# A hybrid LRU and attention block on eight cores: 26 raw places for the FFN's weights, and the attention by pairs of head groups

### What does this kernel compute?

```python
def reference(x, ...):                      # x: (1, 1024, 1024) float32
    h = rms_norm(x, norm_pre_mix)
    lru_u, lru_y, q, k, v, g_lru_pre, g_attn_pre = split(h @ w_in, [1280, 1280, 1024, 256, 256, 1024, 1024])
    g_lru, g_attn = sigmoid(g_lru_pre + b_gate[:1024]), sigmoid(g_attn_pre + b_gate[1024:])
    # branch A: causal conv of width 4, input and recurrence gates from 16 blocks of 80x80, scan
    u = conv(lru_u) + conv_b
    r, i = sigmoid(blocks(u, w_rg) + b_rg), sigmoid(blocks(u, w_ig) + b_ig)
    a = exp(-8 * r * softplus(-lru_lambda))
    hid = scan(a, sqrt(1 - a ** 2) * (i * u))           # h_t = a_t h_(t-1) + b_t
    lru_out = hid * gelu(lru_y)
    # branch B: 16 heads of 64 in 4 groups (one key and value head each), chunks of 64 rows;
    # a row sees its own chunk and the one before, with ALiBi and one sink logit per head
    p = softmax([q @ k.T / 8 + alibi, sink])[..., :-1]
    attn_out = p @ v
    merged = g_lru * (lru_out @ w_lru_br) + g_attn * (attn_out @ w_attn_br)
    x = x + rms_norm(merged @ w_out, norm_post_mix)
    h = rms_norm(x, norm_pre_ffn)
    f = (silu(h @ w_ffn_gate) * (h @ w_ffn_up)) @ w_ffn_down          # 1024 -> 2816 -> 1024
    return x + rms_norm(f, norm_post_ffn)
```

### Which lines change?

The diff has two parts.

**The FFN's places.** The FFN now goes round 26 raw places: four rows of `f_raw`, eight of the twelve `x_rows` (rows 4 to 7 of `x_f` and `xl_f`), the other six rows of `f_raw`, the four of `w_raw` in the order in which they come free, and the last four `x_rows` (rows 2 and 3). Its split places are again eight, but only two of them rows of `x_hi` and `x_lo`; the other six are those of the units in front of it. Units, order and the places of everything in front of the FFN stay.

**The attention by pairs.** `scores(p)` makes two groups at once, matmul by matmul alternating between rows 0 to 63 and 64 to 127, into different banks. The value tile is stored as keys 0 to 127 and 64 to 191, each 128 rows high. `turn_probs(p)` makes 16 transposes into three banks: of the even group keys 64 to 191, of the odd group keys 0 to 127, and in the third the 64 keys that are left of each, above one another. So there are three copies and three subtractions for a pair, each of 128 rows, where there were four and four. Each pair has buffers of its own. `weigh_values(p)` makes six matmuls with 128 rows and six with 64, the latter alternating between the halves. Banks, waits and the order of work on TensorE, ScalarE and VectorE are set anew.

```diff
+X_AT = F_AT + F_RAW + len(ONCE)
+F_RING = ([F_AT + i for i in range(4)] + [X_AT + i for i in range(8)] + [F_AT + i for i in range(4, F_RAW)]
+          + last_used(FRONT_RAWS, RAW) + [X_AT + i for i in range(8, X_RAW)])
+F_ROWS, F_REST, F_OLD_B, F_X = 4, 12, 16, 18 + RAW
+F_SPLIT_RING = [SPLIT + B_SPLIT + i for i in range(X_SPLIT)] + last_used(FRONT_SPLITS, SPLIT + B_SPLIT)
...
-        pt_hl = [at(f"pt_hl{i}", [P, 2, 2, GRP * OWN], F32R, reg_hl + i * 16 * W) for i in range(2)]
+        pt = [[at(f"pt{i}_{p}", [P, 2, GRP * OWN], F32R, place) for i, place in enumerate(places)]
+              for p, places in enumerate(((reg_hl, reg_hl + 4 * W, reg_hl + 16 * W), (reg_hl + 20 * W, reg_tok, reg_q)))]
...
-        S_BANK = (0, 2, 4, 0)
+        S_BANK = (0, 2, 4, 2)
-        PT_BANK = (2, 4, 2, 4)
-        PV_BANK = (7, 6, 7, 6)
+        PT_BANK = ((0, 1, 7), (4, 5, 7))
+        PV_BANK = (6, 3, 4, 5)
...
                 elif n >= N_FFN:
-                    sync.wait_ge(*((pv_done, KV) if n < N_FFN + 4 else (unit_done, done("lru", KR - 1))))
-                    if n - N_FFN >= F_RAW - 2:
-                        sync.wait_ge(w_lo_made, SPLITS[N_FFN])
+                    turn = n - N_FFN
+                    sync.wait_ge(*((pv_done, KV) if turn < F_ROWS else
+                                   (w_lo_made, SPLITS[U["attn0", 2] + 1]) if turn < F_ROWS + 4 else
+                                   (w_lo_made, SPLITS[U["attn1", 1] + 1]) if turn < F_REST else
+                                   (unit_done, done("lru", KR - 1)) if turn < F_OLD_B else
+                                   (w_lo_made, SPLITS[N_FFN]) if turn < F_X else (unit_done, done("attn1", 3))))
+                    if F_OLD_B <= turn < F_X:
                         sync.wait_ge(unit_done, DONE[max(FULL)])
+                    elif turn >= F_X:
+                        sync.wait_ge(merged, 5)
...
-                                   (biased, KV) if ONCE[n] < ONCE_T + 3 else (pt_done, KV)))
+                                   (biased, KV) if ONCE[n] < ONCE_T + 3 else (pt_done, 3 * PAIRS)))
...
-            def scores(g):
+            def scores(p):
...
-                    last = products(ps[:, S_BANK[g] + a // 2, (a % 2) * KW:(a % 2 + 1) * KW],
-                                    q_hi[r, c[0], c[1]], q_lo[r, c[0], c[1]], k_hi[r, p, :], k_lo[r, p, :], True, True)
+                    for i, (q, k) in enumerate(((q_hi, k_hi), (q_lo, k_hi), (q_hi, k_lo))):
+                        for g in (2 * p, 2 * p + 1):
+                            r = group_rows(g)
+                            last = mm(ps[:, S_BANK[g] + a // 2, (a % 2) * KW:(a % 2 + 1) * KW], q[r, c, o], k[r, p, :],
+                                      start=(i == 0), stop=(i == 2))
...
-            def turn_probs(g):
+            def turn_probs(p):
+                even, odd, rest = PT_BANK[p]
+                pe.wait_ge(probed, 2 * (p + 1))
+                if p == 0:
+                    pe.wait_ge(biased, 2)
+                    pe.wait_ge(dve_out, 4)
+                else:
+                    pe.wait_ge(biased, KV)
+                for g, bank, first in ((2 * p, even, CH), (2 * p + 1, odd, 0)):
+                    for a in range(GRP):
+                        last = nc.tensor.transpose(ps[:, bank, a * OWN:(a + 1) * OWN], prob(g, a)[:, first:first + P], eye[:])
+                    last.then_inc(pt_done, 1)
+                if p:
+                    pe.wait_ge(pt_lo_made, 3)
...
+                    nc.tensor.transpose(ps[:, rest, a * OWN:(a + 1) * OWN], prob(2 * p + 1, a)[:, CH:KEYS], eye[:])
...
-            def weigh_values(g):
+            def weigh_values(p):
+                pe.wait_ge(pt_lo_made, 3 * (p + 1))
+                if p == 0:
+                    pe.wait_ge(dve_out, 5)
+                    pe.wait_ge(lru_made, 1)
...
             for i in range(2):
                 own_unit("y2", i)
-            scores(1)
             pe.wait_ge(dve_out, 3)
             for i in range(2):
                 own_unit("gl0", i)
-            scores(2)
+            scores(1)
             for i in range(2, 4):
                 own_unit("gl0", i)
-            scores(3)
             pe.wait_ge(act_out, 5)
             for i in range(2):
                 own_unit("ga1", i)
             turn_probs(0)
             for i in range(2, 4):
                 own_unit("ga1", i)
+            turn_y(0, 8)
             turn_probs(1)
-            turn_y(0, 8)
-            turn_probs(2)
             weigh_values(0)
             turn_y(8, 2)
-            weigh_values(1)
-            turn_probs(3)
-            weigh_values(2)
             for k in range(KR):
...
                 if k == 2:
-                    weigh_values(3)
+                    pe.wait_ge(lru_made, 2)
+                    weigh_values(1)
...
             exps(0)
-            hi_upto(U["gl0", 3] + 1)
+            exps(1)
             gate_root(KR - 1)
             own_out("y2", y_f[:, 1024:D_RNN])
             act.wait_ge(act_out, 5)
             fn(y_f[:], y_f[:], ACT.Gelu_apprx_tanh).then_inc(y_gelu, 1)
-            exps(1)
             exps(2)
+            hi_upto(U["lru", 1] + 1)
+            exps(3)
             branch_gate(0)
+            branch_gate(1)
             probs_hi(0)
...
             softmax_in(0)
             softmax_in(1)
             softmax_out(0)
+            softmax_out(1)
+            softmax_in(2)
             amplitude(KR - 1)
             recur(KR - 1)
-            softmax_in(2)
+            gate_out(2)
             softmax_in(3)
-            gate_out(2)
-            softmax_out(1)
             softmax_out(2)
+            lo_upto(U["lru", 0] + 1)
+            softmax_out(3)
+            lo_upto(U["lru", 1] + 1)
             probs_lo(0)
...
```

More of the change, by code:

```diff
@@ L151 @@
             for n in range(N_UNITS)]
-SPLIT_SLOT = [None if n in FULL else ring(SPLITS[n], SPLIT, SPLITS[N_B_SPLIT], [SPLIT] + SPLIT * [None],
-                                          SPLITS[N_FFN], [SPLIT + B_SPLIT + i for i in range(F_SPLIT)]) for n in range(N_UNITS)]
+SPLIT_SLOT = [None if n in FULL else ring(SPLITS[n], SPLIT, SPLITS[N_B_SPLIT], B_SPLIT_RING,
+                                          SPLITS[N_FFN], F_SPLIT_RING) for n in range(N_UNITS)]
 def raw_turn(n):
@@ L292, in build @@
             t[:, 4:8, 2 * OWN * i:2 * OWN * (i + 1)] for t in (x_f, xl_f) for i in range(3)]
+        x_rows = [t[:, row, :] for rows in (range(4, 8), (2, 3)) for t in (x_f, xl_f) for row in rows]
         def raw_of(n):
@@ L461, in statistics @@
                 pe.wait_ge(summed, KD - 1)
-                tiles = [(c * OWN, OWN) for c in range(W // OWN)] + [(W - KEYS, P), (W - CH, CH)]
+                tiles = [(c * OWN, OWN) for c in range(W // OWN)] + [(W - KEYS, P)]
                 for a, (t, rows) in enumerate(tiles):
@@ L574, in value_unit @@
                     k, c = 4 * i + q, slice(q * D_KV, (q + 1) * D_KV)
-                    for a, rows in enumerate((P, CH)):
-                        t = slice(W - KEYS + a * P, W - KEYS + a * P + rows)
-                        last = products(ps[0:rows, 4 + a, 0:D_KV], x_hi[:, k, t], x_lo[:, k, t],
+                    for a in range(2):
+                        t = slice(W - KEYS + a * CH, W - KEYS + a * CH + P)
+                        last = products(ps[:, 4 + a, 0:D_KV], x_hi[:, k, t], x_lo[:, k, t],
                                         hi_of(n)[:, c], lo_of(n)[:, c], k == 0, k == KD - 1)
@@ L623, in turn_probs @@
                 for a in range(GRP):
-                    c = slice(a * OWN, (a + 1) * OWN)
-                    nc.tensor.transpose(ps[:, PT_BANK[g], c], prob(g, a)[:, 0:P], eye[:])
-                    last = nc.tensor.transpose(ps[0:CH, PT_BANK[g] + 1, c], prob(g, a)[:, P:KEYS], eye[:])
+                    nc.tensor.transpose(ps[:, rest, a * OWN:(a + 1) * OWN], prob(2 * p + 1, a)[:, CH:KEYS], eye[:])
+                for a in range(GRP):
+                    last = nc.tensor.transpose(ps[0:CH, rest, a * OWN:(a + 1) * OWN], prob(2 * p, a)[:, 0:CH], eye[:])
@@ L1281, in lru_out @@
                 dve.wait_ge(h_kept, t.stop)
[L1282 removed]
+                tt(lru_f[:, t, :], h_own[:, t, :], banks(2)[:, 0:n * OWN].rearrange("p (k t) -> p k t", k=n), ALU.mult)\
                     .then_inc(lru_made, 1)
```

133 lines of the change are left out of this document (56 added, 77 removed).

### What does the profiler show before the change?

One profiled execution on the slowest core, in us unless ns is written; L12 is line 12 of the kernel. 1 busy time (PEld: TensorE's weight loads), 2 busy tenths in 40 slices (PEclk: granted clock), 3 DMA queues, 4 the chain that ended last, 5 costly groups with the idle time before them and its releaser, 6 DMA issues.

```text
span 423.3 us, 4948 instructions; the slowest of 8 cores (419.5 to 423.3 us)
## 1 busy us (share of the span) xinstructions
PE 396.4 (94%) x1798; PEld 305.7 (72%) x1798; DVE 347.9 (82%) x389; ACT 302.3 (71%) x383; POOL 21.4 (5%) x39
## 2 busy tenths in 40 slices
PE   7899999999999989999799998999989999999883
PEld 7688987778878868777456755687767887777662
DVE  1797999888797979798757798998999888978773
ACT  3994449676868494856677789695789677777653
POOL 1000010020000010003100103000000000000000
PEclk9899999999999999999999999999999999999988
DMA  7974234343533251317579999993999999999931
GB/s 190 281 236 149 76 103 135 98 102 110 161 98 102 74 163 51 124 51 213 158 214 297 333 329 309 297 314 133 253 330 339 333 322 313 339 341 337 297 137 50
DMA packets 29128, 87.74 MB, mean 207 GB/s; under 512 B 3168, under 2 KB 8288, under 8 KB 28976
## 3 DMA queue, kind: packets, MB, share of 16 engines
q1 hardware_dynamic: 27280, 80.81, 60.6%
q0 software_dynamic: 1824, 6.62, 5.6%
HBM read 84.54 MB, written 0.52 MB: 201 GB/s over the span
## 4 chain that ended last, share of the span: by engine, by line
PE 32%; DVE 24%; DMA 20%; ACT 17%; issue 6%; DVEq 0%; SPq 0%; ACTq 0%
DMA f_raw<-w_units 18%; PE ps L483 10%; DVE uc L1179 6%; PE ps L538 5%; DVE g_i L1205 4%; PE ps L540 4%; PE ps L539 4%; PE ps L550 3%; DVE x_lo L1110 3%; ACT L908 2%; DVE g_i L1194 2%; DVE uc L1197 2%; ACT g_r L903 2%; ACT g_e L893 2%; ACT g_i L908 2%
## 5 line engine op out<-in xcount | busy, mean ns | idle before, releaser
L1110 DVE TENSOR_TENSOR x_lo<-f_raw,x_hi 128x1024 fp32r<-128x1024 f32 x50 | 60.0, 1221 | 9.7 <-ACT x_hi L842 8.9
L1110 DVE TENSOR_TENSOR w_lo<-w_raw,w_hi 128x1024 fp32r<-128x1024 f32 (+1 forms) x46 | 50.6, 1103 | 16.1 <-ACT w_hi L842 16.1
L842 ACT ACTIVATE x_hi<-f_raw 128x1024 fp32r<-128x1024 f32 x50 | 51.9, 1056 | 14.5 <-DMA f_raw<-w_units 13.9
L483 PE MATMUL ps<-x_hi,w_hi 128*128 128x512 f32 x160 | 50.6, 398 | 3.2 <-DVE x_lo L1120 3.2
L842 ACT ACTIVATE w_hi<-w_raw 128x1024 fp32r<-128x1024 f32 (+1 forms) x46 | 43.1, 956 | 14.6 <-PE ps L483 5.9
L483 PE MATMUL ps<-x_hi,w_lo 128*128 128x512 f32 x160 | 50.4, 397 | 0.0
L483 PE MATMUL ps<-x_lo,w_hi 128*128 128x512 f32 x160 | 50.2, 396 | 0.0
L1179 DVE SCALAR_TENSOR_TENSOR uc<-u_raw,par,uc 128x1024 f32<-128x1024 f32 x30 | 38.5, 1285 | 3.1 <-ACT uc L868 2.4
L483 PEld LDWEIGHTS ps<-x_hi,w_hi 128*128 128x128 f32 x160 | 30.1, 190 | 10.6 <-issue 3.3
L538 PE MATMUL ps<-x_hi,h_hi 128*128 128x512 f32 x88 | 35.7, 406 | 0.8 <-DVE h_lo L1396 0.8
L483 PEld LDWEIGHTS ps<-x_lo,w_hi 128*128 128x128 f32 x160 | 30.4, 190 | 6.9
(11 more groups left out here) (232 smaller groups left out, 870.1 us busy)
## 6 DMA issues: line engine op xcount, KB each, us to landing
w_raw<-w_units SPq DMA_DIRECT2D x64, 512.0 KB, 7.0
f_raw<-w_units SPq DMA_DIRECT2D x51, 512.0 KB, 18.8
b_raw<-w_units SPq DMA_DIRECT2D x12, 512.0 KB, 9.4
x_raw<-x_t SPq DMA_DIRECT2D x8, 512.0 KB, 9.3
xl_f<-w_units SPq DMA_DIRECT2D x7, 512.0 KB, 9.1
w_raw<-w_gates SPq DMA_DIRECT2D x10, 256.0 KB, 2.7
x_f<-w_units SPq DMA_DIRECT2D x5, 512.0 KB, 13.5
mix_hl<-uc_hl POOLq DMA_DIRECT2D x12, 128.0 KB, 4.3
```

The source lines that it names most:

```text
L483: last = mm(ps[:, bank + b, :], w[:, c], x[:, k, b * 512:(b + 1) * 512], start=(k == 0 and i == 0), stop=(k == KD - 1 and i == 2))
L842: fn(shaped(hi_of(n)[:, c], n), raw_of(n), ACT.Copy).then_inc(w_hi_made, 1)
L1110: tt(shaped(lo_of(n)[:, c], n), raw_of(n), shaped(rd(hi_of(n)[:, c]), n), ALU.subtract).then_inc(w_lo_made, 1)
```

### How fast was the old version?

| | |
|---|---|
| time, median of 3 runs | 426.59 us (426.12 to 427.3) |
| the profiled execution | 425.11 us; span of its slowest core, core 4, 423.3 us (the cores: 419.5 to 423.3) |
| TensorE busy | 396.4 us, 94% of the span |
| VectorE, ScalarE, GpSimd busy | 347.9 us (82%), 302.3 us (71%), 21.4 us (5%) |
| moved by DMA | 87.74 MB, 207 GB/s over the span |
| the chain that ended last | PE 32%, DVE 24%, DMA 20%, ACT 17%, issue 6%; its largest item is the load of `f_raw`, 18% |
| granted TensorE clock | full from the third of the page's 40 slices to the 38th, 0.988 in the mean |

### What was expected?

The FFN is bound by its weight loads, whose start TensorE's progress through attention and LRU sets. Places 0, attention by pairs about -3.8 us; 3.8 off the median 426.59 gives 422.8 us, range 420.0 to 427.0.

### What happened to the run time?

Run time went down by 1.2%.

The changed kernel takes **421.09 us** (median of 5 runs, 420.19 to 427.93), the kernel before 426.59 on the same chip: ratio 0.9881, 95% interval 0.9846 to 0.9916. The forecast was 422.8.

What follows compares the result with a forecast made beforehand.

Steps and rivals of the forecast that it cites:

- The frame: Whole kernel: end is start of the FFN's loads, 66 loads of 1.60 us and a 14.5 us tail; TensorE sets the start.
- the places are worth nothing: FFN loads: going from 14 to 26 places gains 0, as the first issue stands behind out 7 and the queue is full.
- the places pay: Rival, FFN loads: with more places they run at 340 GB/s instead of 327, 4.0 us more, 418.8; chance 0.12.
- The walk of the attention: Attention, through all queues: lru 0 at 263.35 instead of 266.89 (-3.5 us), attn0 0 -3.85, out 5 issued at 288.0.
- GpSimd's scaling of the last group ends before its transposes: Attention, before turn_probs(1): the scaling holds nothing up, as the transposes wait for VectorE's subtractions anyhow; no time counted.
- The values' -1.4: Value matmuls on TensorE: three pair slots replace six matmuls per pair of groups, -3 x 0.235 us, twice, -1.4 us.
- no overlap: Attention's 64-row matmuls: if the two halves don't run side by side, 1.4 of the 3.8 us is lost: 424.2.
- At most 0.2, left out: Near 36 us: one statistic matmul, one short root and one short reciprocal gone, at most 0.2 us, not counted.
- the copies bind: Rival, attention: ScalarE's and VectorE's chain up to gate_out(3) eats the 3.5 us; no change, 426.3; chance 0.15.
- the clock: Rival, TensorE from 251 us: after waits its granted clock drops to 0.58, up to 10.1 us lost, 431.5; chance 0.13.
- if the clock drops after 249: Sign, TensorE in the attention: a clock drop after 249 us would show the prediction wrong.
- No idle DMA between 286 and 300: Sign, DMA queues ahead of the FFN: no idle stretch from 286 to 300 us, with out 5 issued near 288.

Runs made afterwards that it cites:

- e1: The kernel before with only the FFN's 26 places and their waits, attention unchanged; ratio to the kernel before 0.9982.
- e8: The changed kernel with the new ring starting at out 5 instead of up 0, so out 5 to out 7 take new places; one execution, 414.04 us.
- e11: The changed kernel with only the first 8 of the FFN's 26 raw places; ratio to the kernel before 0.9880.
- e10: The changed kernel with 12 score matmuls of one group ahead of the other's 12, and 64-row value matmuls right behind each group's 128-row ones; ratio to before 0.9865.
- e3: The changed kernel with gate_out(2) ahead of the last amplitude on VectorE; ratio to the kernel before 0.9886.
- e4: e3 with softmax_in(2) also ahead of softmax_out(1) and the low half of lru 1 behind gate_out(3) on VectorE; ratio to the kernel before 0.9855.
- e6: The changed kernel with score and 64-row value matmuls three of one group, then three of the other; ratio to the kernel before 0.9820.

### Why was the prediction right, and where it missed?

**The frame held.** The end is the start of the FFN's loads, 66 loads and a tail, and TensorE's progress through the attention sets the start: up 0's issue moved by 4.26 us and the last load by 4.60 (on core 4 it is taken at 405.22, 405 forecast; in part by luck, as out 5 went out 1.7 us later there than forecast and the loads from up 0 on took 111.7 us instead of 113.1). The rate stayed, and **the places are worth nothing** (e1), for the reason given: the first issue stands behind out 7 (e8), and the queue is full anyhow (e11). With that the rival "the places pay" falls, and so does the reading of TensorE's repeated waits by the Trainium skill (Perfetto Trace Analysis, Identifying Performance Opportunities): more buffers behind out 7 left the time where it was.

**The walk of the attention was right in its order and 1.0 us too good.** On the least core out 5 moved by 2.80 us after y2's landing, not 3.85; lru 0 by 2.77, not 3.5. Three of its terms were mis-sized:

- *"GpSimd's scaling of the last group ends before its transposes"* failed. The timelines of GpSimd and VectorE on core 4, and TensorE's wait on core 3:

```profile
241.77 1.46 POOL L469 TENSOR_TENSOR xl_f<-xl_f,stat 128x768 f32<-128x768 f32 x1 [9.05 <-DVE stat L1290]
...
254.53 2.35 POOL L469 TENSOR_TENSOR xl_f<-xl_f,stat 128x768 f32<-128x768 f32 x1 [9.17 <-DVE stat L1290]
257.19 2.36 POOL L469 TENSOR_TENSOR xl_f<-xl_f,stat 128x768 f32<-128x768 f32 x1 [0.31 <-DVE stat L1290]
```

```profile
254.08 0.15 DVE L1288 TENSOR_TENSOR stat<-stat 128x4 f32<-128x4 f32 x1
...
254.36 1.19 DVE L1137 TENSOR_TENSOR b_lo<-xl_f,b_hi 128x1024 fp32r<-128x1024 f32 x1
256.19 0.71 DVE L1288 TENSOR_TENSOR stat<-stat 128x4 f32<-128x4 f32 x1 [0.64 <-ACT stat L984]
...
257.03 1.20 DVE L1137 TENSOR_TENSOR w_lo<-xl_f,w_hi 128x1024 fp32r<-128x1024 f32 x1
```

```profile
261.17 1.09 PE L653 MATMUL ps<-eye,xl_f 128*128 128x128 f32 x8 [1.36 <-POOL xl_f L469]
```

  A scaling that starts right behind a low half takes 2.35 us instead of 1.46, and the small sum that meets the scaling 0.71 instead of 0.15. TensorE's wait for the scaling before turn_probs(1), 1.36 us on the five cores without a fall of the clock there, costs nothing: weigh_values(0) waits for VectorE's gate_out(3) all the same. The sum is on VectorE's chain to lru 0 and lengthens it by at most 0.56 us. Against the walk, shifted by the 0.63 us that y2 1 landed later on core 4, the subtractions end 0.3 us late; another 0.2 goes between gate_out(3) and weigh_values(0), and 0.25 in weigh_values(0) with turn_y, 2.65 us instead of 2.40. The collision stood in the trace before, where the same sum took 0.89 us (GpSimd, then VectorE, core 4):

```profile
253.73 2.89 POOL L443 TENSOR_TENSOR xl_f<-xl_f,stat 128x768 f32<-128x768 f32 x2 [11.13 <-DVE stat L1263]
```

```profile
255.76 0.89 DVE L1263 TENSOR_TENSOR stat<-stat 128x4 f32<-128x4 f32 x1 [0.68 <-ACT stat L953]
```

- *The values' -1.4* is -2.17 (e10), as the changes between row counts cost too. That is more gain, not less; what the walk had too short is the call itself, some 2.4 us instead of 2.15.
- Behind lru 0 the walk took 24.65 us to out 5; it is 24.92.

The lower bound for the halves, "no overlap", did not come.

**"At most 0.2, left out" failed:** the statistic's part is worth 0.81 in the mean (16.96 to 16.15), 0.27 on every core and the rest by fewer falls of the clock. That it made up for most of what the walk had too much was luck: -0.8 and about -3.5 in the means, against nothing and -3.85. The means also hold the falls of the clock near 268 us in the kernel before, where out 5 came 25.6 to 25.8 us behind lru 0 on four cores and 24.95 to 24.98 on the others; the changed kernel has 24.9 on all, which is 0.4 of its gain in the mean and stood in no term. Nor was the tail foreseen: core 4's is 12.9 us instead of 14.5, as the fall of the clock near 410 didn't recur; in the mean it is 0.3 less.

**The rival "the copies bind"** has its mechanism (e3, e4) but not its size: the chain of copies ends earlier all the same. **The rival "the clock"** was argued from the wrong view. The page's slices are 10.6 us long and show one core; in windows of 2 us the clock falls to 0.5 after such waits in both kernels, on 4 of 8 cores near 268 us before (after some 1.55 us of standing, which all eight cores have) and on 3 near 252 in the changed kernel. Near 210 us, where core 4 stood 2.55 us without a fall, it fell on cores 0, 2 and 6 of the same execution after 2.81, 2.58 and 2.33 us. Core 4 of the changed kernel:

```profile
250.00:252.00 2.00, 0.01 (x1) 0.04 (x1) 1.97 (x4) 1.99 (x11) 0.00 (x0) 1.00 1.00 315
252.00:254.00 2.00, 2.00 (x11) 2.00 (x12) 1.90 (x4) 1.88 (x2) 0.00 (x0) 0.58 0.99 210
254.00:256.00 2.00, 2.00 (x9) 1.47 (x8) 1.52 (x5) 1.80 (x9) 1.47 (x1) 0.57 0.71 184
```

Such a fall takes some 1.7 us from TensorE, not up to 10; here it cost the end nothing, for lru 0 on core 4 comes 32.46 us after y2's landing, as on cores without one (32.43). By its own sign, "if the clock drops after 249", the prediction would be wrong on three cores; the sign was badly chosen, as TensorE has room there.

**"No idle DMA between 286 and 300"** failed too: the idle stretch belongs to the wait for out 5 and moves with it.

### What carries over to other kernels?

A new place for data pays only where the transfer that uses it is not queued behind one that waits: give the places to the first unit that waits. When TensorE gets faster, walk the queues of the engines that empty PSUM, GpSimd against VectorE included, before adding up matmuls. Read the granted clock per core in windows of 2 us.

### What did the runs show of the hardware?

- The clock fell to 0.50 not only after waits but behind 20 matmuls of two columns (2.27 us), with TensorE counted as busy all the time, on 11 of 24 cores. A fall took some 1.7 us of TensorE's time (twice that on two cores of e3); what reached the next event was 1.1 us near 36, 0.8 near 268 in the kernel before, and nothing near 252 in the changed one.
- Matmuls of the two halves ran side by side also when three of one half stood ahead of three of the other in the program (e6), but with 12 ahead of 12 only some three did (e10).
- GpSimd's scaling and a VectorE operation with two operands in SBUF don't overlap: 2.35 instead of 1.46 us beside a low half of 1.19, and 1.47 in e4 (at 254.83 on core 0), where it ran beside the subtractions that read PSUM. The Trainium skill (SBUF — State Buffer, SBUF: two separate sides) says that the two engines lock a pair of ports for a whole instruction each, and that VectorE with two SBUF inputs is such a case; the rows agree, with either engine as the one held up.
